# The 64 step-size columns of a state-space projection computed inside the first group's B/C unit

**Profiler page.** How to read it: one execution, slowest core, us unless ns; L and a number is a source line. 1 busy time by engine, 2 the same in 40 slices (tenths; PEclk the granted TensorE clock), 3 DMA queues, 4 the chain that set the end, 5 groups by cost and what they waited for, 6 DMA issues and landing times. The chain is left out here.

```text
span 2889.6 us, 36004 instructions
## 1 busy us (share of the span) xinstructions
PE 2781.2 (96%) x13209; PEld 2322.3 (80%) x13209; DVE 1633.0 (57%) x1931; ACT 1330.6 (46%) x1587; POOL 161.5 (6%) x123
## 2 busy tenths in 40 slices
PE   7999999999978999999999989999999999999998
PEld 6888888878866888888788878877778888887886
DVE  4577777675465555555544455455455555555444
ACT  4455554444365544444443454342355444454343
POOL 1111111110010000000000010000000000000000
PEclk9899999999989999999999999997999999999999
DMA  6555555536533555555555466640445555555552
GB/s 212 177 165 189 179 188 186 188 145 237 189 131 113 194 186 181 184 187 185 187 197 189 160 199 186 196 160 1 175 148 188 189 178 186 187 189 188 189 190 101
DMA packets 222833, 505.45 MB, mean 175 GB/s; under 512 B 15234, under 2 KB 51122, under 8 KB 202026
## 3 DMA queue, kind: packets, MB, share of 16 engines
q1 hardware_dynamic: 218778, 479.98, 49.8%
q0 software_dynamic: 3984, 24.50, 2.4%
HBM read 499.12 MB, written 5.32 MB: 175 GB/s over the span
## 5 line engine op out<-in xcount | busy, mean ns | idle before, releaser
L1435 DVE TENSOR_TENSOR w_lo<-raw,w_hi 128x2048 fp32r<-128x2048 f32 (+3 forms) x472 | 1038.4, 2204 | 1001.5 <-ACT w_hi L640 989.3
L640 ACT ACTIVATE w_hi<-raw 128x2048 fp32r<-128x2048 f32 (+3 forms) x472 | 869.7, 1844 | 1223.7 <-PE PB L1020 824.0
L1018 PE MATMUL PB<-w_hi,hT_hi 128*128 128x512 f32 (+2 forms) x2656 | 1019.5, 384 | 3.7 <-DVE hT_lo L1464 2.8
L1020 PE MATMUL PB<-w_hi,hT_lo 128*128 128x512 f32 (+2 forms) x2656 | 1007.3, 379 | 0.0
L1019 PE MATMUL PB<-w_lo,hT_hi 128*128 128x512 f32 (+2 forms) x2656 | 1006.2, 379 | 0.0
L1018 PEld LDWEIGHTS PB<-w_hi,hT_hi 128*128 128x128 f32 x2656 | 505.3, 190 | 94.5 <-issue 3.1
L1020 PEld LDWEIGHTS PB<-w_hi,hT_lo 128*128 128x128 f32 x2656 | 504.6, 190 | 92.9
L1019 PEld LDWEIGHTS PB<-w_lo,hT_hi 128*128 128x128 f32 x2656 | 505.5, 190 | 90.4 <-issue 1.7
L1062 PE MATMUL PB<-w_hi,hT_hi 128*128 128x512 f32 x560 | 152.2, 394 | 5.0 <-ACT big L655 2.2
L1062 PE MATMUL T<-w_hi,hT_hi 128*128 128x512 f32 x560 | 149.8, 389 | 1.3 <-ACT big L776 1.3
L1062 PE MATMUL PB<-w_lo,hT_hi 128*128 128x512 f32 x560 | 150.0, 390 | 0.0
(11 more groups left out here) (257 smaller groups left out, 1732.9 us busy)
## 6 DMA issues: line engine op xcount, KB each, us to landing
raw<-in_ffn_w_up_dram SPq DMA_DIRECT2D x88, 1024.0 KB, 5.0
raw<-in_w_up_dram SPq DMA_DIRECT2D x88, 1024.0 KB, 5.0
raw<-in_ssd_w_in_dram SPq DMA_DIRECT2D x64, 1024.0 KB, 5.3
raw<-in_ffn_w_down_dram SPq DMA_DIRECT2D x44, 1024.0 KB, 4.8
raw<-in_w_down_dram SPq DMA_DIRECT2D x44, 1024.0 KB, 4.9
raw<-in_w_in_dram SPq DMA_DIRECT2D x40, 1024.0 KB, 5.0
raw<-in_ssd_w_out_dram SPq DMA_DIRECT2D x32, 1024.0 KB, 4.8
raw<-in_ssd_w_in_dram SPq DMA_DIRECT2D x64, 256.0 KB, 3.2
```

What stands on the lines that cost most here:

```text
L640: nc.scalar.activation(dst, src, ACT.Copy).then_inc(hi_ready, 1)
L1018: nc.tensor.matmul(o, h, wh[:, c, :], start=(k == 0), stop=False)
L1020: ins = nc.tensor.matmul(o, l, wh[:, c, :], start=False, stop=(k == KC - 1))
L1435: V.tensor_tensor(dst, src, h.bitcast(F32), ALU.subtract).then_inc(lo_ready, 1)
```

**Old kernel.**

| what | value |
|---|---|
| time, median of 3 runs | 2893.8 us (2892.64 to 2895.66) |
| span of the profiled execution, from its first to its last instruction | 2889.6 us |
| TensorE products busy | 2781.2 us (96% of the span) |
| weight loads busy, beside the products | 2322.3 us (80%) |
| VectorE busy | 1633.0 us (57%) |
| ScalarE busy | 1330.6 us (46%) |
| GpSimd busy | 161.5 us (6%) |
| mean granted TensorE clock | 0.975 of full speed |

**Reference program.**

```python
def _ssd_mixer(h, w_in, conv_w, conv_b, dt_bias, a_log, d_skip, norm_g, w_out):
    proj = h @ w_in
    z, xbc, dt = jnp.split(proj, [SSD_D_INNER, SSD_D_INNER + SSD_CONV_DIM], axis=-1)
    xbc = jax.nn.silu(_causal_dwconv(xbc, conv_w, conv_b)).astype(f32)
    xs, bm, cm = jnp.split(xbc, [SSD_D_INNER, SSD_D_INNER + G * N], axis=-1)
    dt = jax.nn.softplus(dt.astype(f32) + dt_bias.astype(f32)).reshape(bsz, nc, Q, G, J)
    a = dt * (-jnp.exp(a_log.astype(f32))).reshape(G, J)
    a_cs = jnp.cumsum(a.transpose(0, 3, 4, 1, 2), axis=-1)
    xdt = xs * dt[..., None]
    decay = jnp.exp(jnp.where(causal, a_cs[..., :, None] - a_cs[..., None, :], -jnp.inf))
    cb = jnp.einsum('bclgn,bcsgn->bgcls', cm, bm)
    y_diag = jnp.einsum('bgjcls,bcsgjp->bclgjp', cb[:, :, None] * decay, xdt)
    ...
    y = _rmsnorm(y * jax.nn.silu(z.astype(f32)), norm_g)
    return y.astype(h.dtype) @ w_out
```

**Patch.** The step-size columns no longer have a unit of their own. The first group's B/C unit is 320 columns wide: 128 of B, 128 of C and the 64 step-size columns, loaded by three DMAs for each quad (`dt_landed` counts the third). The products of this unit run where those of the step-size unit ran, behind the transposition of x. The step-size columns are evacuated from columns 256 to 319 of its result. The exponentials, the softplus (`time_steps` on ScalarE and VectorE) and the cumulative sums on TensorE, which came between or ahead of the units, now come behind the splitting of the first xs unit and, on TensorE, behind its second quad. Groups 1 to 7 are as before.

```diff
--- before.py
+++ after.py
@@ -93,7 +93,8 @@
         _r += _k


-U_KV, U_DT, U_SSD = 0, 2, 3
+U_KV, U_SSD = 0, 2
+BCD = 2 * NST + HEADS
 U_WOUT = U_SSD + 3 * GROUPS
 U_XQ = U_WOUT + DI // P // 4
 U_XO = U_XQ + 1
@@ -321,6 +322,7 @@

         raw_landed = [sem(f"raw_landed{j}") for j in range(4)]
         c_landed = [sem(f"c_landed{j}") for j in range(4)]
+        dt_landed = [sem(f"dt_landed{j}") for j in range(4)]
         odd_landed = [sem(f"odd_landed{j}") for j in range(4)]
         hi_ready, lo_ready = sem("hi_ready"), sem("lo_ready")
         quad_used = sem("quad_used")
@@ -466,8 +468,13 @@
             for tt in range(TT):
                 sp.dma_start(xt[:, tt, :], I["x"][0, tt * P:(tt + 1) * P, :]).then_inc(x_landed[tt], 16)
             load_up(4, w_kv, XW, BLK)
-            load_up(4 * U_DT, w_ssd, DT_COL, HEADS)
-            with nc.sync.Fori(1, GROUPS + 1) as g1:
+            for j in range(4):
+                sp.wait_ge(lo_ready, 4 * U_SSD - 3 + j)
+                for c0, n, at, landed_at in ((B_COL, NST, 0, raw_landed), (C_COL, NST, NST, c_landed), (DT_COL, HEADS, 2 * NST, dt_landed)):
+                    sp.dma_start(quad(raw, j, BCD)[:, :, at:at + n], w_ssd[:, 4 * j:4 * j + 4, c0:c0 + n]).then_inc(landed_at[j], 16)
+            load_up(4 * (U_SSD + 1), w_ssd, XS_COL, BLK)
+            load_up(4 * (U_SSD + 2), w_ssd, 0, BLK)
+            with nc.sync.Fori(2, GROUPS + 1) as g1:
                 q = g1 * 12 + (4 * U_SSD - 12)
                 for j in range(4):
                     sp.wait_ge(lo_ready, q - 3 + j)
@@ -648,11 +655,11 @@
                 act.wait_ge(c_landed[j], g * 16 + 16)
                 hi(g * 12 + 4 * U_SSD, g * 48 + landed(U_SSD), j, 2 * NST)

-            def evac(q, pair, dst, n=BLK, func=ACT.Copy, scale=1.0):
+            def evac(q, pair, dst, n=BLK, func=ACT.Copy, scale=1.0, c0=0):

                 act.wait_ge(quad_used, q + 4)
                 for tt in range(TT):
-                    ins = nc.scalar.activation(dst[:, tt, 0:n], PB[2 * pair + tt][:, 0:n], func, scale=scale)
+                    ins = nc.scalar.activation(dst[:, tt, 0:n], PB[2 * pair + tt][:, c0:c0 + n], func, scale=scale)
                 ins.then_inc(proj_evac, 1)

             def square(n, tt, src, scratch):
@@ -743,20 +750,25 @@
             hi_unit(1)
             evac(0, 0, u2[:, 0])

-            hi_unit(U_DT, HEADS)
-            h_hi(N_X, 0, "norm_pre", 0, 4 * U_DT - 3)
+            for j in range(4):
+                act.wait_ge(c_landed[j], 16)
+                act.wait_ge(dt_landed[j], 16)
+                hi(4 * U_SSD, landed(U_SSD), j, BCD)
+            h_hi(N_X, 0, "norm_pre", 0, 4 * U_SSD - 3)
             evac(4, 1, u2[:, 1])
             h_hi(N_X, 1, "norm_pre", 0)

-            for j in range(4):
-                hi_bc(0, j)
             act.wait_ge(cols_ready, 2)
-            evac(4 * U_DT, 0, sp_tmp[0].rearrange("p (a h) -> p a h", a=TT), HEADS)
-            act.wait_ge(small_landed, 48)
-            nc.scalar.activation(a_log, a_log, ACT.Exp).then_inc(exp_done, 1)
-            act.wait_ge(exp_asked, 1)
-            nc.scalar.activation(sp_tmp[2], sp_tmp[2], ACT.Exp).then_inc(exp_done, 1)
+            act.wait_ge(kv_stored, 32)
             tb = TB["ssd"]
+
+            def time_steps():
+                evac(4 * U_SSD, 0, sp_tmp[0].rearrange("p (a h) -> p a h", a=TT), HEADS, c0=2 * NST)
+                evac(4 * U_SSD, 0, u_bc, 2 * NST)
+                act.wait_ge(small_landed, 48)
+                nc.scalar.activation(a_log, a_log, ACT.Exp).then_inc(exp_done, 1)
+                act.wait_ge(exp_asked, 1)
+                nc.scalar.activation(sp_tmp[2], sp_tmp[2], ACT.Exp).then_inc(exp_done, 1)

             def decays(g):
                 act.wait_ge(diff_ready, g + 1)
@@ -790,10 +802,11 @@

                 for j in range(4):
                     hi(q + 4, land(1), j)
-                evac(q, pair[0], u_bc, 2 * NST)
                 if prev:
+                    evac(q, pair[0], u_bc, 2 * NST)
                     states_out(g * 4 + tb[0])
                 else:
+                    time_steps()
                     act.wait_ge(exp_asked, 2)
                     nc.scalar.activation(dte, dte, ACT.Exp).then_inc(exp_done, 1)
                     nc.scalar.activation(eacs, acs[:, 1, :], ACT.Exp).then_inc(exp_done, 1)
@@ -834,7 +847,6 @@
                 hi_next(3)
                 evac(q + 8, pair[2], zs, BLK, ACT.Silu)

-            act.wait_ge(kv_stored, 32)
             group(0, 0, False, True)
             with nc.scalar.Fori(0, GROUPS // 2 - 1) as i:
                 group(i * 2 + 1, 1, True, True)
@@ -1155,7 +1167,6 @@
             up(0, 0, BLK, None, {0: turn_other_rows}, (N_MEM, xn_big))
             up(4, 1, BLK, None, {1: turn_keys, 2: lambda: norm_transposes(N_X, xt, (0,))})

-            up(4 * U_DT, 0, HEADS, E_KV, None, (N_X, xt), True)
             tb = TB["ssd"]

             def cumulative_sums():
@@ -1227,10 +1238,12 @@
                 q = g * 12 + 4 * U_SSD
                 late = (lambda f: lambda: f(g - 1)) if prev else (lambda f: lambda: None)
                 pair = [(U_SSD + odd_group + k) % 2 for k in range(3)]
-                up(q, pair[0], 2 * NST, g * 3 + (E_SSD - 2), {1: late(back_xs)})
-                if not prev:
-                    cumulative_sums()
-                up(q + 4, pair[1], BLK, g * 3 + (E_SSD - 1),
+                if prev:
+                    up(q, pair[0], 2 * NST, g * 3 + (E_SSD - 2), {1: late(back_xs)})
+                else:
+                    up(q, pair[0], BCD, E_KV, None, (N_X, xt), True)
+                up(q + 4, pair[1], BLK, g * 3 + (E_SSD - 1) if prev else E_KV + 1,
+                   {1: cumulative_sums, 2: lambda: turn_bc(g)} if not prev else
                    {0: late(states_and_diagonal), 1: late(from_states), 2: lambda: turn_bc(g), 3: late(turn_y)})
                 up(q + 8, pair[2], BLK, g * 3 + E_SSD, {0: lambda: cb_products(g), 1: lambda: turn_xs(g)})

@@ -1573,23 +1586,21 @@
                 own(V.tensor_copy(vbc[:, 2 * b:2 * b + 2, :], T2[b]))
                 signal(te[b])
             signal(kT_copied)
-            lo_unit(U_DT, HEADS)
+            lo_unit(U_SSD, BCD)
             for tt in range(TT):
                 h_lo(N_X, tt, "norm_pre", 0)
-            for j in range(4):
-                lo(4 * U_SSD, j, 2 * NST)
-
-
-            dve.wait_ge(proj_evac, E_DT)
-            dve.wait_ge(small_landed, 48)
-            dve.wait_ge(kv_stored, 32)
-            own(V.memset(yssq[:, 0, :], 0.0))
-            t0 = sp_tmp[0].rearrange("p (a h) -> p a h", a=TT)
-            own(V.tensor_tensor(t0, t0, dt_bias.unsqueeze(1).broadcast_to([P, TT, HEADS]), ALU.add))
-            softplus(sp_tmp, 2)
-            own(V.tensor_copy(vb[:, 0:128], sp_tmp[0]))
-            V.scalar_tensor_tensor(da, dt, -1.0, a_log.unsqueeze(1).broadcast_to([P, TT, HEADS]), ALU.mult, ALU.mult)\
-                .then_inc(da_ready, 1)
+
+            def time_steps():
+                dve.wait_ge(proj_evac, E_DT)
+                dve.wait_ge(small_landed, 48)
+                dve.wait_ge(kv_stored, 32)
+                own(V.memset(yssq[:, 0, :], 0.0))
+                t0 = sp_tmp[0].rearrange("p (a h) -> p a h", a=TT)
+                own(V.tensor_tensor(t0, t0, dt_bias.unsqueeze(1).broadcast_to([P, TT, HEADS]), ALU.add))
+                softplus(sp_tmp, 2)
+                own(V.tensor_copy(vb[:, 0:128], sp_tmp[0]))
+                V.scalar_tensor_tensor(da, dt, -1.0, a_log.unsqueeze(1).broadcast_to([P, TT, HEADS]), ALU.mult, ALU.mult)\
+                    .then_inc(da_ready, 1)

             def sums():
                 dve.wait_ge(tf[2], TB["dt"][2] + 1)
```

**Outcome.** The edit hardly moved the run time (-0.42%).

The kernel after takes 2883.57 us (median of 5 runs, 2876.05 to 2886.37) against 2894.7 us for the kernel before beside it: a ratio of 0.9958 with a 95% interval of 0.9946 to 0.9969, or 12 us less (9 to 16 us). In a second measurement of the same kernel the ratio was 0.9954 (0.9941 to 0.9968), with a median of 2880.09 us against 2893.17 us.

What follows compares the result with a forecast made beforehand. TensorE was taken to bound the kernel where the change acts. The terms, -16.7 + 1.3 + 0.3 + 1.3 = -13.8 us, gave a predicted 2880 us, range 2876 to 2886 us.

Steps and rivals of the forecast that it cites:

- The clock falls in the narrow unit, and that is much of its cost: In the 64-column step-size unit: 0.179 us a product, much of it because the granted clock fell to 0.50 there.
- The products themselves cost: Two first-group units become one: 96 weight loads and products go; 30.3 us become 13.6 us, so 16.7 us less.
- The price of the width: In the merged unit: 320 columns cost about 0.142 us a product, from 0.227 us for 512 at full clock.
- No fall of the clock: In the merged unit: no fall expected, since 256 columns were enough for the clock to rise; no separate size.
- the larger last quarter to be split: Just ahead of the transposes and copies of x: the last quarter to split grows fivefold, giving back about 1.3 us.
- The late softplus and sums: Behind the xs copies: the chain ends about 110.8 us, the xs unit's second quarter at 110.7 us; 0.3 us back.
- The decay exponents of the first group: Ahead of the next group's ScalarE copies: about 7 us later, using up slack; 0 to 3 us, likeliest 1.3 us.
- Nothing behind it gives this back: Behind the changed stretch: the whole 13.8 us gain should remain, since TensorE is busy for 96% of the span.

**Why it became 12 us faster, and where the prediction held.**

The main cause: 96 weight loads and products are gone, and the products that are left run at full clock, where the unit of 64 columns spent most of its time at half clock. The two units of 64 and 256 columns took 30.32 us on TensorE; the merged one of 320 columns takes 14.16 us, in both traces of the new kernel. That is 16.2 us less, about half of it from the clock and half from the products. A part of it is lost again ahead of and behind the unit: counted from the last product ahead of the x transposes to the products of B and C in the second group, the stretch took 132.03 us before and 117.96 and 119.63 us after, so 14.1 and 12.4 us less. The measured ratios of 0.9958 and 0.9954 are 12 and 13 us.

The rows that end this count, the products of B and C in the second group, of before, of the kernel after and of its second trace (minus 76.56, 78.39 and 77.50 us):

```profile
208.59 0.71 PE L1187 MATMUL T<-big 128*128 128x128 f32 x4
```

```profile
196.35 0.71 PE L1198 MATMUL T<-big 128*128 128x128 f32 x4 [0.21 <-ACT big L826]
```

```profile
197.13 0.71 PE L1198 MATMUL T<-big 128*128 128x128 f32 x4 [0.56 <-ACT big L826]
```

Point by point:

- **The clock falls in the narrow unit, and that is much of its cost: right, and shown, but for what starts the fall.** In the kernel before TensorE was at half clock from 3.6 us behind the start of the 64-column unit to 3.5 us behind the start of the 256-column one, 17 us in all (the two stretches below hold the fall and the rise; the third number from the right is the granted clock). With the separate unit kept, but widened from 64 to 256 columns, both units ran at full clock and took 23.1 instead of 30.3 us although they moved more columns, and the kernel was 4 us faster (ratio 0.9987, 0.9978 to 0.9997). With the merged unit's products made as two of 256 and 64 columns the clock held as well, and the unit took 21.5 us. So 7 to 9 us of the 16.2 us come from the clock. Only one trace of the kernel before was kept, but the granted clock of its 21 timed runs agrees: 0.974 in the mean, against 0.977 in the 10 runs with the widened unit. In these other kernels TensorE waited longer ahead of the transposes of x and the clock fell there, for 3 to 7 us; no run has the narrow unit behind another wait, so what starts its fall is not shown, only that the half clock lasted 17 us with it and 3 to 7 us without it.

```profile
88.00:90.00 2.00, 2.00 (x14) 2.00 (x13) 1.11 (x1) 0.86 (x1) 0.00 (x0) 0.61 0.00 0
...
104.00:106.00 2.00, 2.00 (x13) 2.00 (x13) 1.50 (x6) 0.31 (x1) 0.00 (x0) 0.62 0.29 53
```

- **The products themselves cost: right, and shown.** From two units of 256 columns to one of 320 it is another 9.0 us (23.12 to 14.16 us). Where 92 of the merged unit's products were made as two of 256 and 64 columns, with everything else as in the new kernel, the unit took 7.4 us longer at full clock, 0.080 us for each product added. A product with a weight load of its own gets little cheaper when it is narrow: at full clock it costs 0.112 us with 64 columns (by the rows below, from the kernel before, 31 steps apart), 0.120 us with 256, 0.147 us with 320 and 0.227 us with 512. The Trainium skill ("TensorE: Matmul & The Clock Gate", section "LDWEIGHTS (loading the stationary operand)") puts a weight load at its columns divided by 1.2, in ns; for 128 columns that is 107 ns, an estimate by that page. The 0.112 us of the 64-column products agree with it at full clock only: at half clock they took 0.213 us. The weight loads' busy time doesn't show by itself where a product stops getting cheaper: it is 2.00 of 2.00 us with 64 and 256 columns and with 320 as well, and 1.65 of 2.00 us in the 512-column unit behind the merged one.

```profile
84.84 0.27 PE L1018 MATMUL PB<-w_hi,hT_hi 128*128 128x64 f32 x1 [0.88 <-issue]
...
88.30 0.28 PE L1019 MATMUL PB<-w_lo,hT_hi 128*128 128x64 f32 x1
```

- **The price of the width, 0.142 us for a product of 320 columns by scaling that of 512: a little low.** It is 0.147 us, and the unit 14.16 instead of 13.6 us. From 320 to 512 columns the price rises by 0.080 us, 0.0004 us a column; by that, as an estimate, 0.014 us of each product do not go with its columns, and scaling in proportion misses a part of them.
- **"No fall of the clock": right for the unit, missed ahead of it.** The forecast gave 1.3 us for the larger last quarter to be split just ahead of the transposes of x. It makes TensorE wait 4.09 us instead of 2.85 us there (3.59 us with the separate unit 256 columns wide), and behind the longer waits the transposes ran at half clock for a part: they took 5.44 and 6.75 us instead of 4.17 us. From the last product ahead of them to the next unit it became 1.4 and 2.7 us more.
- **The late softplus and sums, 0.3 us: right.** The chain ends 0.06 us ahead of the sums. The last product ahead of them starts at 112.90 us and the sums at 113.43 us, 0.53 us for a step that is 0.23 us between two products of this unit: TensorE loses 0.3 us.
- **The decay exponents of the first group come later against TensorE's own order, 1.3 us likeliest: too much.** They end 34.6 us behind the first product of the xs unit instead of 29.3 us (5 us later, where the forecast had about 7) and hold ScalarE for 2.40 us, but slack takes it up: the waits of TensorE that the table of waits lists from 100 to 200 us are 0.2 us in one trace and 0.6 us in the other.

The forecast of 13.8 us less (2880 us) thus had the mechanism, and its closeness is in part luck: the width and the start were priced 0.6 to 2.0 us too low, the decays about 1 us too high. "Nothing behind it gives this back, since TensorE is busy for 96% of the span" does not follow, and it is not shown: of the 14.1 and 12.4 us by the second group the two traces have 7.5 and 6.4 us left at the end of the span. A part is in falls of the clock: near 630 and 2023 us TensorE goes to half clock in all three traces of kernels with the merged unit and in neither of the two with a separate unit, behind idle times that are the same in all five. By products of 512 columns at 0.43 instead of 0.23 us that is some 3 to 5 us, an estimate from these traces. The timed runs keep 12 and 13 us, and five traces do not tell how much of these falls belongs to the change.

**What to carry to other kernels.**

Where each product brings its own weight load, a narrow unit costs nearly as much on TensorE as one several times as wide (here 0.112 us a product with 64 columns and 0.120 us with 256, at full clock), and the clock may stay low in it and in what comes behind; put its columns into a neighbour that has the same stationary operand. Price both parts, products saved and clock held, from the steps between starts, and check what the wider unit does to the copies ahead of it. A chain that moves behind other work costs only what its end comes later than its use (here 0.3 us): count it against the engine's own order, not against the clock on the wall.

**What the hardware showed beside that.**

- TensorE was never idle in the 64-column unit, and its clock still fell to 0.50 (1.2 GHz) 3.6 us after the unit's start. Products of 64 columns that alternate with products of 256, each with its weight load, kept 1.00 for the whole 21.5 us.
- The same idle time is followed by a fall in one place and not in another. Ahead of the transposes of x, 2.85 us idle were followed by no fall within the transposes (the one trace of the kernel before), and 3.59 to 4.10 us by a fall in the four traces of the other kernels. But ahead of the first unit from the memory TensorE is idle for 2.82 to 2.85 us in all five traces, and in all five the clock then stands at half in that unit, though its products move 512 columns. In the kernel before it fell 1.2 us behind the unit's start:

```profile
25.83 0.50 PE L1018 MATMUL PB<-w_hi,hT_hi 128*128 128x512 f32 x1 [2.83 <-DVE hT_lo L1464]
...
26.00:27.00 1.00, 1.00 (x5) 0.82 (x6) 1.00 (x6) 1.00 (x4) 0.00 (x0) 1.00 1.08 426
27.00:28.00 1.00, 1.00 (x4) 0.71 (x3) 1.00 (x5) 1.00 (x2) 0.00 (x0) 0.51 1.00 418
```

- One kernel's runs spread over 10 us: 2888.65 to 2898.51 us in 21 runs of the kernel before, though the three runs of the table lay about 3 us apart. The two traces of the new kernel differ near the start, in instructions that are the same: the mean granted clock from 30 to 33 us was 0.59 in one and 0.98 in the other. The Trainium skill ("TensorE: Matmul & The Clock Gate", section "What's actually happening") says that the window over which the clock gate decides runs freely and doesn't start anew with a kernel. The two traces are in keeping with that; no run here shows it.
